# Moving twelve input-projection columns of the second half of the sequence, and the work that follows from them, behind the first gathers of the expert mixer

## What was changed

`ZFRONT` goes from 31 to 26: the seven recurrent columns of the second half come first, and its other twelve (trailing means, short convolution, convolution gate and value) are made behind the first gathers, one every four gathers from the fourth on, in two halves of four matmuls. What follows from them is spread in the same manner: the trailing means from gather 19, the short convolution from 45, the gated product at 62, one tap of 31 per gather from 70, the layer norm of the convolution from 107 to 129. For this the ring of the gathers has seven slots for the first 56 gathers and eight afterwards (before: five slots for nine gathers, then eight), keys come in loads twice as large, and buffers are laid out anew. Two transposes of the activations (`turn_x(2)`, `turn_x(3)`) also move behind later steps.

```diff
 RING = 8
-SLOT_OF = [0, 1, 2, 3, 4, 0, 1, 2, 3] + [(5, 6, 7, 4, 0, 1, 2, 3)[k % 8] for k in range(8 * 65)]
-FREE = (0, 1, 2, 3, 4, 9, 10, 11)
-FRESH = 9
+FRESH = 56
+SLOT_OF = [k % 7 for k in range(FRESH)] + [(7, 0, 1, 2, 3, 4, 5, 6)[k % 8] for k in range(8 * 65)]
+FREE = (0, 1, 2, 3, 4, 5, 6, FRESH)
...
 ZORDER = [(i, 0) for i in (4, 5, 6, 7, 8, 9, 10, 0, 1, 2, 3, 15, 16, 11, 12, 13, 14, 17, 18)] \
-    + [(i, 1) for i in (0, 1, 2, 3, 15, 16, 11, 12, 13, 14, 17, 18, 4, 5, 6, 7, 8, 9, 10)]
+    + [(i, 1) for i in (4, 5, 6, 7, 8, 9, 10, 15, 16, 17, 18, 13, 14, 11, 12, 0, 1, 2, 3)]
 ZCOUNT = {zc: n + 1 for n, zc in enumerate(ZORDER)}
-ZFRONT = 31
-Z_HIGH = 35
+ZFRONT = 26
+ZLATE = len(ZORDER) - ZFRONT
...
+def z_slot(i):
+
+    return 3 + 4 * i
+
+
+POOL_MM_AT, GATE_SIG_AT = 33, 50
+WINDOWS_AT, Q_AT, SHORT_AT, GLU_AT = 19, 36, 45, 62
+TAPS_AT = 70
+MEAN_AT, CENTER_AT, VAR_AT, CROOT_AT, SCALE_AT, CSIG_AT, SWISH_AT = 107, 108, 123, 124, 125, 127, 129
...
-BLOCKS = z_blocks(0, ZFRONT) + out_blocks(0, 0, 2) + z_blocks(ZFRONT, ZFRONT + 1) + out_blocks(0, 2, 6) + z_blocks(ZFRONT + 1, ZFRONT + 2) \
-    + out_blocks(0, 6, 8) + out_blocks(1, 0, 5) + z_blocks(ZFRONT + 2, len(ZORDER))
+BLOCKS = z_blocks(0, ZFRONT) + out_blocks(0, 0, 8) + out_blocks(1, 0, 5) + z_blocks(ZFRONT, len(ZORDER))
...
-            for n in range(n_out + 5, len(BLOCKS)):
+            n_late = BLOCK_OF[("z", ZFRONT)]
+            for n in range(n_out + 5, n_late + 3):
                 weights(n)
...
+                if n == 1:
+                    for i in range(3, 7):
+                        weights(n_late + i)
                 if n == 2:
+                    for i in range(8, ZLATE):
+                        weights(n_late + i)
...
+            def behind():
+
+                for i in range(ZLATE):
+                    j = ZFRONT + i
+                    n = BLOCK_OF[("z", j)]
+                    for half in range(2):
...
+                            if z_slot(i) > POOL_MM_AT:
+                                pe.wait_ge(S["pool_out"], 4)
+                        for k in range(4 * half, 4 * half + 4):
...
+                yield MEAN_AT
+                conf_mean(1)
+                yield VAR_AT
+                conf_variance(1)
...
-            zcol(2)
-            turn_x(2)
-            zcol(2)
-            turn_x(3)
+            zcol(4)
...
                 first.until(C_G + 2 * q + 1)
-                zcol()
             sample_sum(0)
             first.until(C_L1)
-            zcol()
+            turn_x(2)
             for lv in range(1, LEVELS):
                 base = C_LV + 6 * (lv - 1)
                 first.until(base)
-                zcol()
+                if lv == 1:
+                    turn_x(3)
+                elif lv >= 3:
+                    if lv == 3:
+                        pe.wait_ge(S["hT_done"], TILES + 1)
+                    zcol()
...
-                if c == 3:
-                    pe.wait_ge(S["samp_out"], 1)
-                    pool_product(1)
-                zcol()
+                if c < 3:
+                    zcol()
                 first.until(C_CH + 6 * c + 3)
             assert zn[0] == ZFRONT
             first.until(C_LN)
-            pe.wait_ge(S["pool_out"], 4)
+            pe.wait_ge(S["samp_out"], 1)
             first_out(0, 0, 2)
-            zcol()
             first.finish()
             pe.wait_ge(S["short_done"], 1)
             pe.wait_ge(S["conf_out"], 1)
             first_out(0, 2, 6)
-            zcol()
             pe.wait_ge(S["rwkv_out"], 1)
             first_out(0, 6, 8)
             first_out(1, 0, 1)
-            conf_mean(1)
             turned(0, 0)
             turned(0, 1)
 
...
+                deferred.until(k)
                 later.until(pace(k + PE_AHEAD))
 
             query(0)
-            conf_variance(1)
             score(0)
             first_out(1, 1, 8)
-            zcol(3)
             turned(1, 0)
             turned(1, 1)
             query(1)
             score(1)
-            pe.wait_ge(S["z_copied"], Z_HIGH)
-            sums(0, 0)
-            sums(0, 1)
-            zcol()
-            sums(0, 2)
-            sums(0, 3)
-            zcol()
-            assert zn[0] == len(ZORDER)
+            for s in range(4):
+                sums(0, s)
...
+                for i in range(ZLATE):
+                    yield z_slot(i) + 2
+                    j = ZFRONT + i
...
+                    f(dsts[col_], ps[:, 7, 0:GT], ACT.Copy).then_inc(S["z_copied"], 1)
...
                 if c == 2:
                     sample_output()
-                else:
-                    taps(3)
                 first.until(C_CH + 6 * c + 3)
-                taps(3)
-            first.until(C_LN + 2)
-            taps(64)
             first.finish()
...
+            def behind():
+
+                for k in range(CK):
+                    yield TAPS_AT + k
+                    taps(1)
+                yield CENTER_AT
+                conf_center(1)
+                yield SCALE_AT
+                conf_scale(1)
+                yield SWISH_AT
...
                 pool.wait_ge(S["z_copied"], ZCOUNT[(16, 1)])
...
+            def behind():
+
+                for at_, part in ((WINDOWS_AT, windows_second), (Q_AT, q_second), (SHORT_AT, short_second), (GLU_AT, glu_second)):
+                    yield at_
+                    steps = part()
+                    if steps is not None:
+                        for n, _ in enumerate(steps):
+                            yield at_ + n + 1
 
...
             pool.wait_ge(S["gk_copied"], 2)
             masks(0)
-            glu(1)
             samples_end()
             short_samples()
-            windows_second()
-            short(1)
-            pool.tensor_copy(tails[:, :, 45:47], qpad[:, :, SEQ:SEQ + 2]).then_inc(S["tails_done"], 1)
 
...
                     k = TOPK * u + s
+                    deferred.until(k)
                     later.until(pace(k - POOL_AHEAD))
```

More of the change, by code:

```diff
@@ L277, in build @@
         _, ssc_out = take(2, NS, SK - 1)
+        _, lora = take(GW)
+        _, poolw = take(2, 128)
         def cst(name):
@@ L297, in build @@
         o_h = o_r + 3344 + 256
-        o_hb = o_ring + RING * ROW - 3 * KT * 128 - KT * GT
-        o_w = o_hb + KT * GT
-        assert o_w + 3 * KT * 128 == o_up and o_h + KT * GA <= o_hb and o_hb >= o_ring + 5 * ROW
+        o_hb = o_ring + 7 * ROW
+        o_w = o_p + 9216
+        o_x23 = o_ring + 11264
+        assert o_h + KT * GA <= o_x23
         hT = (at(o_h, KT, GA), at(o_hb, KT, GT))
@@ L303, in build @@
         gg_a = at(o_r, 2, GT)
-        lora_a = at(o_r + 1536, GW)
         sp = at(o_r + 1792, 2, NS, CH)
         ssp = at(o_n2, 2, NS, CH)
-        xn1 = [at(o_up + U * i, D) for i in (2, 3, 7)]
+        xn1 = [at(o_up + U * i, D) for i in (2, 3, 7)] + [at(o_x23, D), at(o_x23 + D, D)]
         o_pb = o_p + 5 * U
-        o_elb = o_pb + 7 * GT
-        xs = (at(o_x0, 7, GA), at(o_pb, 7, GT))
+        o_xb = o_p + 2 * U
+        o_elb = o_xb + 7 * GT
+        o_q = o_elb + 7 * 2 * GT
+        assert o_q + 3 * 512 + 256 == o_w
+        xs = (at(o_x0, 7, GA), at(o_xb, 7, GT))
         el = [[at(o + 2 * n * i, 2, n) for i in range(7)] for o, n in ((o_el, GA), (o_elb, GT))]
-        assert o_elb + 7 * 2 * GT <= o_pb + 6 * U
-        lora_b = at(o_pb + 6 * U, GW)
         def packed(*offs):
             return tuple(at(o, GU, CH) for o in offs)
[L319 to L331, removed]
+        lt = packed(o_el, o_xb + 3584)
+        atok = packed(o_el + U, o_xb + 512)
+        btok = packed(o_el + 2 * U, o_xb + 1024)
+        mt = packed(o_up + 7 * U, o_xb + 3072)
+        ktok = packed(o_up + 8820, o_xb + 1536)
+        vtok = packed(o_up + 8820 + U, o_xb)
+        grb = packed(o_r + 512, o_xb + 2048)
+        grk = packed(o_r + 1024, o_xb + 2560)
+        tinv = packed(o_up, o_xb + 4608)
+        lm = packed(o_up + U, o_xb + 4096)
+        kd = packed(o_up + 4 * U, o_p + U)
+        bd = packed(o_up + 5 * U, o_p + U + 512)
+        ar = (at(o_up + 6 * U, 2, GC, 2, CH), at(o_p, 2, GC, 2, CH))
         bonus_a = at(o_up + 8 * U, 2, GT)
@@ L352, in build @@
-        csq = (at(o_r + 2816, 2, GA), at(o_p + 7 * NT + 512, 2, GT))
-        w_aside = [at(o_p + 11 * NT + D * i, D) for i in range(len(ASIDE))]
-        assert 11 * NT + len(ASIDE) * D <= o_elb + 4 * 2 * GT - o_p
-        ctmp = at(o_r + 2816, 2, NS, CK)
[L356 to L360, removed]
+        zr = (at(o_xb, 7, GA), at(o_p, 7, GT))
@@ new lines, in build @@
+        zg0 = at(o_xb + 7 * GA, 4, GA)
+        o_z8 = o_xb + 3 * D
+        z80 = at(o_z8, 8, GA)
+        zb0, zc0, zd0, zh0 = (z80[:, i:i + 2, :] for i in (0, 2, 4, 6))
+        assert 11 * GA <= 3 * D
+        w_aside = [at(o_xb + D * i, D) for i in range(len(ASIDE))]
+        o_g = o_z8 + 8 * GA
+        gpad = (at(o_g, 2, CK - 1 + GT), at(o_q, 2, CK - 1 + GT))
+        cacc = (at(o_g + 572, 2, GA), yb[:, 2:4, 0:GT])
+        o_g += 572 + 2 * GA
```

(131 more changed lines are left out.)

238 lines of the change are left out of this document (105 added, 133 removed).

## What the kernel has to compute

```python
def token_mixers(h, bufs, start_pos, wl):
    z = jnp.matmul(h, wl['w_in'])                       # 2432 columns = 19 of 128
    za, zb, zc, zd = jnp.split(z, _offsets(IN_SIZES), axis=-1)
    glu = za[..., :GROUP_W] * jax.nn.sigmoid(za[..., GROUP_W:])
    ca, new_conf = causal_dwconv(glu, conf_buf, wl['conf_dw_w'])        # 31 taps
    ya = jax.nn.silu(layernorm(ca + wl['conf_dw_b'], ...))
    yb, new_shift, new_wkv = rwkv7_time_mix(zb, shift_buf, wkv_s, wl)
    gate_b, gate_c, hc = jnp.split(zc, 3, axis=-1)
    cc, new_sc = causal_dwconv(gate_c * hc, sc_buf, wl['sc_conv_w'])    # 3 taps
    yc = gate_b * cc
    yd, new_pool = multiscale_pool(zd, pool_buf, start_pos, ...)        # windows 2, 4, 8, 16
    return jnp.matmul(jnp.concatenate([ya, yb, yc, yd], -1), wl['w_out']), ...

def peer_ffn(x, wq, k1, k2, u_tab, v_tab):
    # 8 heads: scores against 2 x 128 keys, top 16 of each, top 16 of the 256 sums
    ...
    hsel = jnp.einsum('tsd,td->ts', u_tab[eb], xb)      # 128 experts per position
    wgt = gb * jax.nn.gelu(hsel, approximate=False)
    return jnp.einsum('ts,tsd->td', wgt, v_tab[eb])
...
h = x + token_mixers(rmsnorm(x)) ;  x = h + peer_ffn(rmsnorm(h)) ;  y = rmsnorm(x)
```

## Where the time went without the edit

| what | value |
|---|---|
| time, median of 3 runs | 1650.69 us (1650.07 to 1650.92) |
| profiled execution, its own time | 1652.13 us |
| span of its profile | 1650.3 us |
| mean granted TensorE clock | 0.816 of full speed |
| busy: TensorE, VectorE, ScalarE, GpSimd | 75%, 73%, 42%, 52% of the span |
| queue of the gathers | 545.29 MB in 520 gathers, 80.6% of 16 DMA engines |
| other DMA | 58.86 MB, 10.9% |
| chain that ended last, by engine | DMA 45%, TensorE 22%, VectorE 14%, GpSimd 6%, ScalarE 5% |

### Profiler output for the unedited kernel

How to read it: one execution, slowest core, us unless ns; L and a number is a source line. 1 busy time by engine, 2 the same in 40 slices (tenths; PEclk the granted TensorE clock), 3 DMA queues, 4 the chain that set the end, 5 groups by cost and what they waited for, 6 DMA issues and landing times.

```text
span 1650.3 us, 21351 instructions
## 1 busy us (share of the span) xinstructions
PE 1230.2 (75%) x6384; PEld 569.4 (34%) x6384; DVE 1211.0 (73%) x2911; ACT 692.3 (42%) x1991; POOL 861.6 (52%) x1127
## 2 busy tenths in 40 slices
PE   7998887766776776776976757676767677768665
PEld 6876655321233343322422313232323232323110
DVE  3768866888878777677788786767677767767776
ACT  3222125644444444343454653434344443434444
POOL 0355204755656656465577555655555555555552
PEclk9999999877788888777988787777777776777666
DMA  7321579999999999999999999999999999999996
GB/s 217 118 91 58 131 226 374 388 418 419 417 418 396 408 415 417 417 418 413 355 420 419 416 420 416 420 413 420 416 419 412 412 409 405 409 413 415 417 419 272
DMA packets 109171, 605.52 MB, mean 367 GB/s; under 512 B 22632, under 2 KB 25192, under 8 KB 42496
## 3 DMA queue, kind: packets, MB, share of 16 engines
q0 software_dynamic: 74880, 545.29, 80.6%
q1 hardware_dynamic: 34160, 58.86, 10.9%
q10 hardware_dynamic: 16, 0.02, 0.0%
HBM read 600.94 MB, written 3.19 MB: 366 GB/s over the span
## 4 chain that ended last, share of the span: by engine, by line
DMA 45%; PE 22%; DVE 14%; POOL 6%; ACT 5%; issue 4%; DVEq 3%; SPq 1%; POOLq 0%
DMA arena<-in_uv,arena 44%; PE ps L1002 8%; DVE arena L1938 7%; PE ps L615 4%; POOL arena L2181 4%; DVEq L1385 3%; DVE arena L1388 3%; PE ps L953 3%; PE ps L687 3%; POOL arena L2180 2%; PE ps L972 2%; DVE arena L1394 1%; ACT arena L1315 1%; PE ps L666 1%; ACT arena L1311 1%
## 5 line engine op out<-in xcount | busy, mean ns | idle before, releaser
L1002 PE MATMUL ps<-arena 128*64 128x512 f32 x2048 | 693.2, 786 | 302.6 <-ACT arena L1315 301.6
L1938 DVE CUSTOM_DVE_ANT_0 arena<-arena 128x1024 f32<-128x1024 f32 x520 | 639.2, 1231 | 303.6 <-DMA arena<-in_uv,arena 286.3
L2181 POOL DMA_INDIRECT arena<-in_uv,arena x520 | 588.5, 1132 | 87.0 <-POOL arena L2180 19.3
L2180 POOL TENSOR_TENSOR arena<-arena 1x1 f32<-1x1 f32 x520 | 201.0, 387 | 546.8 <-PE ps L1002 463.3
L1309 ACT ACTIVATE arena<-arena 128x1 f32<-128x1 f32 x520 | 105.2, 202 | 710.6 <-DVE arena L1938 708.6
L1002 PEld LDWEIGHTS ps<-arena 128*64 128x64 f32 x2048 | 132.5, 163 | 736.9 <-ACT arena L1315 645.4
L1315 ACT ACTIVATE arena<-arena 128x64 f32<-128x64 f32 (+1 forms) x520 | 181.5, 349 | 17.0
L1311 ACT ACTIVATE arena<-arena 128x1 f32<-128x1 f32 x520 | 153.2, 295 | 16.9
L953 PEld LDWEIGHTS ps<-arena 128*128 128x128 f32 x1024 | 131.5, 211 | 38.3 <-issue 37.2
L615 PE MATMUL ps<-arena 128*128 128x264 f32 (+1 forms) x608 | 142.2, 388 | 2.8 <-ACT arena L1086 1.7
L953 PE MATMUL ps<-arena 128*128 128x128 f32 x1024 | 137.6, 298 | 1.8 <-DVE arena L1467 1.8
(11 more groups left out here) (155 smaller groups left out, 821.8 us busy)
## 6 DMA issues: line engine op xcount, KB each, us to landing
arena<-in_win SPq DMA_DIRECT2D x38, 512.0 KB, 3.6
arena<-in_wqk SPq DMA_DIRECT2D x60, 256.0 KB, 7.9
arena<-in_wout SPq DMA_DIRECT2D x24, 512.0 KB, 5.7
arena<-in_uv,arena POOLq DMA_INDIRECT x520, 15.0
arena<-in_xp SPq DMA_DIRECT2D x4, 512.0 KB, 6.5
out_yp<-arena SPq DMA_DIRECT2D x4, 512.0 KB
arena<-in_wqk SPq DMA_DIRECT2D x15, 128.0 KB, 8.2
arena<-in_const SPq DMA_DIRECT2D x1, 832.0 KB, 7.5
```

Source lines behind the costliest of these rows:

```text
L1002: last = mm(ps[64 * c:64 * c + 64, b + s % 2, :], diag[:, s % 8, :], ring[:, SLOT_OF[k], D + 512 * c:D + 512 * c + 512], start=(s < 2 and ...
L1938: v.tensor_tensor_reduce(out=here, in0=here, in1=row, scale=1.0, scalar=0.0, op0=MUL, op1=ADD, accum_out=hsel[:, u % 2, s:s + 1]).then_inc ...
L2180: pool.tensor_tensor(carrier[:, 1:2], carrier[:, 0:1], carrier[:, 0:1], ALU.add).then_inc(S["carried"], 1)
L2181: pool.indirect_dma_start(out=ring[:, SLOT_OF[k], :], out_offset=None, in_=a["uv"][:, :], in_offset=bass.IndirectOffsetOnAxis(ap=idx[:, t, ...
```

## Timing with the edit

The edit cost 0.82% of the run time.

The changed kernel takes 1664.04 us against 1650.38 us, 13.7 us more; the ratio is 1.0082 [1.0066, 1.0098]. The forecast was 1642 us, 0.5% faster.

The account below looks back on a forecast made before the run. The DMA engines were taken to bound the kernel once gathers run, with everything ahead of the first gather delaying the end one for one. Terms: -24 - 4 + 9 + 11 = -8 us, so 1642 us, range 1627 to 1660.

Parts of the forecast that it names:

- an earlier start: Ahead of the first gather: seven columns and 62 taps of the second half leave, taking 24 us off.
- a smoother start of the gathers: First 50 us of gathers: seven slots and no columns between the first sums give back 4 of 6 us lost.
- the bytes of later loads: Behind the first gathers: seven more column blocks of 0.52 MB load while DMA is full, costing 9 us.
- VectorE, TensorE and GpSimd: Behind the first gathers: taps lose some 8 us, columns at a lower clock and GpSimd's shared work perhaps 3 more.
- the taps fill VectorE: In 31 gather slots of 2.5 us: 29 us of taps bring VectorE from 0.73 to 1.10, some 8 us lost.
- The columns: Late columns behind the first gathers: 9 us for loads; TensorE's lower clock and GpSimd's shared work together perhaps 3 us.
- GpSimd beside VectorE: Behind the first gathers: GpSimd's shared work, together with TensorE's columns at a lower clock, costs perhaps 3 us.
- The strongest other side: First 130 gathers: VectorE and TensorE idle the DMA 35 us, start gains only 20 us: 1670 us; slower had 0.26.

## Looking back

### Why the prediction was wrong

The prediction added -24 us for an earlier start, -4 us for a smoother start of the gathers, +9 us for the bytes of later loads, and +11 us for VectorE, TensorE and GpSimd, 1642 us in all. The change made the kernel 13.7 us slower.

**The main cause: the taps fill VectorE.** The 31 convolution taps of the second half, two instructions behind each of gathers 70 to 100, were taken for some 8 us and cost about 17. With 29 of the 31 left out the changed kernel took 1647.35 us in place of 1664.04 us, 16.7 us less and at the level of the kernel before (ratio 0.9983 [0.9969, 0.9997]). The same 62 instructions, put into the kernel before with a result that nothing reads and with nothing else changed, made it 1665.25 us (ratio 1.0085 [1.0061, 1.0109]). This is the step that failed most, and it was a size, not a mechanism: the prediction did say that the taps would overfill VectorE. It put VectorE's own load at 0.73, the mean of the late span, where only the expert mixer runs; in the stretch where the taps went the recurrent group of the second half runs as well, and VectorE was already busy 82.34 of 105 us, 0.78. The taps took 0.53 us each there and not 0.47. With these two numbers the prediction's own sum comes to some 16 us in place of 8, an estimate. With the taps VectorE had 109.64 us of work for gathers that had taken 105 us, and they took 124 us, with the DMA share down from 1.00 to 0.90 and VectorE's waits for rows down from 18.8 to 0.8 us. Even one tap instruction per gather, over twice as many gathers, cost 7.4 us.

**The start: right, and a little over-sized.** Columns, taps and GpSimd's work of the second half did stand ahead of the first gather. It was issued 16.5 us earlier (228.28 us, 244.75 us before), not 24. VectorE's first product with a gathered row came 21.1 us earlier, and that with the row of gather 8 came 21.7 us earlier, where the start and its smoothing together had been put at 28; profiles of kernels with the same start gave 18.2 to 25.6 us. VectorE was freed (31.08 of 60 us busy from 125 us to the output projection, 67.03 of 79 before), but TensorE stayed full (54.54 of 60, 66.41 of 79 before), the output projection still waited 10 us for its weights, and the first queries took 1.6 us more.

**The columns: a loss of 21 us where 9 for bytes and 3 for engines were reckoned.** Between the products with the rows of gathers 8 and 72, while the late columns are made, the whole lead went. No single piece carries it: with a quarter of the late columns' matmuls the lead fell by 13.4 us in place of 21.0, and without most of GpSimd's trailing means and short convolution by 14.7 us; these two kernels took 1657.94 and 1656.96 us. A ring of seven slots, put into the kernel before, cost 3.8 us. Moving ScalarE's copies of the columns one gather later took 18.9 us of ScalarE's waits away and won nothing there (21.6 us lost). How the 21 us divide among these pieces stays open.

**The bytes were added where the larger of two should have been taken.** Without nine of the twelve late loads the kernel took 1663.91 us, as long as with them, and the DMA merely ran at 369 GB/s in place of 386. The 9 us were not wrong as a floor: with taps, most of the columns' matmuls and most of GpSimd's work left out together, the same stretch ran at 410 GB/s with a DMA share of 1.00, and was 10 us longer than in the kernel before, about what its further 4.1 MB take. That kernel took 1638.41 us (0.9926 [0.9903, 0.9950]). So bytes and engines look like two limits of one stretch, and the engines were the higher one. That the remaining 10 us are bytes is read from the rates and was not tried by itself.

**GpSimd beside VectorE: named and priced too low.** VectorE's product of 1024 elements took 1331 ns on average in the columns' stretch, 1229 ns before, and 1271 ns with most of GpSimd's late work left out. All of the difference to before lies in eight of 64 products, which took 1.42 to 2.81 us beside an arithmetic instruction of GpSimd; the others took under 1.3 us. Likewise two taps once took 3.63 us in place of 0.88 us while GpSimd ran. The Trainium skill, "SBUF — State Buffer", section "Who interferes with whom", says that a VectorE instruction with two inputs in SBUF contends with a GpSimd instruction that reads SBUF; this trace agrees, by those numbers.

**The strongest other side came near.** The prediction's strongest case against itself said that VectorE and TensorE would become the limit for the first 130 gathers and idle the DMA for 35 us while the start moved by 20, for 1670 us. Measured were 39.5 us lost from gather 8 to 112 against a lead of 21.7 us. That case went by VectorE's load in the gathers just ahead of the taps, 43 of 50 us, and not by the late span. Some 4 us then come back between gathers 180 and 220; why was not tried.

### What to carry to other kernels

Work that is moved behind a stream under a full DMA is free only up to the idle time of each engine in that very stretch, so take the engine's load from the gathers where the work will go, not from a quiet span, and count as room only the time in which it waits for the stream. The DMA and the engines are to be compared before their times are added: here the bytes cost nothing while the engines were slower, and by the rates cost their time once the engines had been relieved. Among the engines the pieces did add up in part: TensorE's columns and GpSimd's work left out gave 7.6 and 6.3 us of the lead singly, and 10.6 us when they were left out together, up to a full DMA. To see where a lead is lost, lay two traces side by side by the number of the work item; here the two losses, one at gathers 8 to 72 and one at 72 to 112, were plain at once.

### What the runs showed of the hardware that was not expected

Spreading VectorE's added instructions over twice as many gathers halved their cost (7.4 us in place of 14.0) and did not remove it, though by the mean load they fitted: over these 62 gathers VectorE was idle 36.6 of 165 us in the kernel before, and 62 instructions at 0.47 us are 29 us. The waits for rows (sum, count, longest), before and with the instructions spread, and the instructions themselves:

```profile
DVE arena L1938 <- DMA arena<-in_uv,arena: 29.3, 35, 1.9
```

```profile
DVE arena L1945 <- DMA arena<-in_uv,arena: 3.1, 4, 0.9
```

```profile
L1395 DVE SCALAR_TENSOR_TENSOR arena<-arena 128x256 f32<-128x256 f32 x59 | 30.9, 525 | 3.4
```

Of the 36.6 us idle only 29.3 us were waits for a row; the rest were gaps of under 0.2 us between instructions. Added work did not fill those: with it VectorE was busy 150.23 of 167 us, and of the 16.8 us idle only 3.1 us were waits for a row. The added instructions took 0.525 us each, so 32.6 us in all, and used up 26.2 us of the waits. The difference, 6.4 us, is an estimate of their cost that lies near the measured 7.4 us.

A GpSimd instruction of 1.29 us on 128x512 elements was enough to stretch one product of VectorE from 1.23 to 2.81 us, while products that met none kept their 1.23 us.
